# Dense products beside a WKV recurrence: in groups behind every other slot instead of one behind most slots

### What is the reference?

```python
def wkv7_scan(state, inputs, reverse):
    def step(S, xs):
        r, w, k, v, a, b = xs
        sa = jnp.einsum('bhvk,bhk->bhv', S, a)
        S = S * w[:, :, None, :] + sa[..., None] * b[:, :, None, :] + v[..., None] * k[:, :, None, :]
        return S, jnp.einsum('bhvk,bhk->bhv', S, r)
    ...

def even_mixer(...):
    al, rl, kl, vl, wdl, adl, gl = split_even(hl @ w_in)
    ac, rc, kc, vc, wdc, adc, gc = split_even(hc @ w_in)
    for d, reverse in enumerate((False, True)):
        ...
        s_ctx, y_c = wkv7_scan(s0, in_c, reverse)
        _, y_l = wkv7_scan(s_ctx, in_l, reverse)
        ...
    yl = (jnp.concatenate([multiscale_pool(al, pool_w, pool_scale), ol], -1) * jax.nn.silu(gl)) @ w_out
```

### What does the change do?

Dense parts are placed only at odd slots of a round (and at the last slot that may hold any). Their number, their order and the share that is due by each slot are unchanged, so that what was due in an even slot is issued in the next odd one. In the fourth round the counts per slot, from slot 0 on, go from 2 1 2 1 1 2 1 2 1 1 2 0 1 1 0 1 1 0 1 2 ... to 0 3 0 3 0 3 0 3 0 2 0 2 0 2 0 1 0 1 0 3 ...; of its 65 slots 51 hold dense parts before and 31 after, and of all 545 slots 377 before and 231 after.

```diff
         for k in range(room):
-            while done < -(-len(atoms) * sum(share[:k + 1]) // sum(share)):
+            while (k % 2 == 1 or k == room - 1) and done < -(-len(atoms) * sum(share[:k + 1]) // sum(share)):
                 job, bank, part = atoms[done]
                 beside[PERIOD * j + k].append((job, bank, part))
                 if part == 15:
```

### What does the profiler show before the change?

One profiled execution on the slowest core, in us unless ns is written; L12 is line 12 of the kernel. 1 busy time (PEld: TensorE's weight loads), 2 busy tenths in 40 slices (PEclk: granted clock), 3 DMA queues, 4 the chain that ended last, 5 costly groups with the idle time before them and its releaser, 6 DMA issues.

```text
span 4091.0 us, 62093 instructions
## 1 busy us (share of the span) xinstructions
PE 3823.0 (93%) x26512; PEld 2178.4 (53%) x26512; DVE 1673.2 (41%) x4131; ACT 784.4 (19%) x1796; POOL 161.5 (4%) x244
## 2 busy tenths in 40 slices
PE   6999999999989999899898999999998899899997
PEld 2444444444446666674345555555555544368886
DVE  1123333320125666318865645554556411323322
ACT  1212222210022222210002222222222100412211
POOL 0000000000000000000001101110110000000000
PEclk7999999999999999899999999999997899999998
DMA  9223333332223555445660001000100112123332
GB/s 373 112 103 154 155 154 154 155 154 72 82 98 140 190 204 187 163 187 216 246 246 26 34 33 34 34 34 33 34 34 22 63 72 82 34 95 109 114 118 89
DMA packets 76272, 474.53 MB, mean 116 GB/s; under 512 B 7136, under 2 KB 16352, under 8 KB 24800
## 3 DMA queue, kind: packets, MB, share of 16 engines
q1 hardware_dynamic: 50400, 366.34, 24.1%
q0 software_dynamic: 15616, 83.89, 5.6%
q10 hardware_dynamic: 9984, 20.32, 1.4%
HBM read 464.23 MB, written 6.29 MB: 115 GB/s over the span
## 4 chain that ended last, share of the span: by engine, by line
PE 85%; DVE 7%; DMA 3%; ACT 2%; issue 2%; ACTq 0%; DVEq 0%
PE ps L482 56%; PE ps L800 9%; PE ps L531 3%; PE ps L497 3%; PE ps L545 3%; DMA X<-w_in 2%; PE ps L538 1%; DMA ring<-w_in 1%; PE ps L832 1%; DVE PR L1626 1%; ACT H L1012 1%; PE ps L705 1%; PE ps L682 1%; PE ps L684 1%; PE ps L690 1%
## 5 line engine op out<-in xcount | busy, mean ns | idle before, releaser
L482 PE MATMUL ps<-H,ring 128*128 128x512 f32 (+1 forms) x4896 | 1944.3, 537 | 57.0 <-ACT H L1012 30.4
L482 PEld LDWEIGHTS ps<-H,ring 128*128 128x128 f32 x4896 | 896.3, 193 | 727.9 <-issue 605.4
L482 PE MATMUL ps<-Y,ring 128*128 128x256 f32 (+1 forms) x2048 | 665.7, 488 | 0.0
L482 PEld LDWEIGHTS ps<-Y,ring 128*128 128x128 f32 x2048 | 391.6, 191 | 272.2 <-issue 245.2
L1499 DVE SCALAR_TENSOR_TENSOR X<-ps,MOD,X 128x256 f32<-128x256 f32 x96 | 43.5, 481 | 576.0 <-PE ps L482 576.0
L800 PEld LDWEIGHTS ps<-X 64*64 64x64 f32 x4864 | 122.7, 138 | 148.7 <-issue 103.9
L800 PE MATMUL ps<-X 64*64 64x64 f32 x4864 | 152.0, 228 | 28.6 <-issue 20.3
L497 PE MATMUL ps<-ring,SC 128*32 128x512 f32 x896 | 133.6, 677 | 36.7 <-DVE SC L1463 20.7
L974 ACT COPY PT<-ps 128x512 f32<-128x512 f32 (+1 forms) x128 | 68.2, 533 | 322.5 <-PE ps L538 322.5
L1352 DVE TENSOR_REDUCE ST<-ps 128x1 f32<-128x512 f32 (+1 forms) x96 | 57.7, 601 | 153.9 <-PE ps L531 152.0
L545 PEld LDWEIGHTS ps<-PT,VA 128*128 128x128 f32 x640 | 85.2, 192 | 24.2 <-issue 21.5
(11 more groups left out here) (331 smaller groups left out, 4265.0 us busy)
## 6 DMA issues: line engine op xcount, KB each, us to landing
ring<-w_in SPq DMA_DIRECT2D x349, 1024.0 KB, 4.8
X<-w_in POOLq DMA_DIRECT2D x48, 1024.0 KB, 5.1
H<-w_in POOLq DMA_DIRECT2D x32, 1024.0 KB, 8.8
X<-ctx_in ACTq DMA_DIRECT2D x2, 2048.0 KB, 29.6
residual_spill<-X ACTq DMA_DIRECT2D x1, 4096.0 KB, 15.9
X<-residual_spill ACTq DMA_DIRECT2D x1, 4096.0 KB, 12.1
X<-x_in ACTq DMA_DIRECT2D x1, 2048.0 KB, 23.6
out<-X ACTq DMA_DIRECT2D x1, 2048.0 KB, 7.9
```

The costliest lines, as they stand in the source:

```text
L482: ins = pe.matmul(ps[0:m, bank, 0:w], wt[:, k * P:k * P + m], rhs(k), start=k == 0, stop=k == KT - 1)
```

### How long did it take before?

| | before |
|---|---|
| median of 3 runs | 4086.4 us (4086.08 to 4087.51) |
| the profiled execution | 4092.49 us, span 4091.0 us |
| TensorE busy (products) | 3823.0 us, 93% |
| VectorE busy | 1673.2 us, 41% |
| ScalarE busy | 784.4 us, 19% |
| GpSimd busy | 161.5 us, 4% |
| chain that ended last | TensorE 85%, VectorE 7%, DMA 3%, ScalarE 2% |

### What happened to the run time?

New time over old: 1.006, so slower.

The changed kernel takes 4109.19 us (median of five runs, 4104.62 to 4118.82) against 4086.08 us for the kernel before in the same comparison: 1.006 times the time, with a 95% interval of 1.0046 to 1.0075. It is 23 us slower by the medians; the two profiled executions lie 14.4 us apart (spans of 4105.4 and 4091.0 us). The loss lies in the first seven rounds: the first begins 1.5 us later (at 2145.4 against 2143.9 us), and from the start of the eighth and last round to the end the old kernel needs 1002.5 us (4091.0 - 3088.5) and the new one 1001.4 us (4105.4 - 3104.0).

A forecast was written before the change was run, and what follows sets the result against it. TensorE was taken to bound the recurrence; about 4 us per round saved by joining against added waits in empty slots, taken as 5 us net for seven rounds, about 34 us, gave 4120 us, range 4084 to 4156 us.

The forecast's parts named there:

- TensorE bounds the recurrence: Fourth round: TensorE busy for 115.13 of 124 us, about 8.9 us waiting; VectorE, busy for 66 us, has slack on average.
- Joining two parts saves about 0.2 us: Runs of dense parts: one holds TensorE 1.06 us, two 1.91 us; 31 runs of 51 left, returning about 4 us per round.
- Empty slots add waiting: Slots without dense work: a direction waits for its helper, covered only by the other's small products; some 16 us per round.
- The count by phases: Per round, with the other direction's cover and newly filled odd slots: waiting grows only to some 16 us, 3 us net.
- The coarser count: Per round: twenty more empty slots at about 0.6 us each, 12.6 us of added waiting, 8.6 us net.
- 5 us net in each of seven rounds: Net loss taken for each of seven rounds, about 34 us in all; the last round changes little.
- The stretch of 124 us: The fourth round as the prediction read it: TensorE busy for 115.13 of 124 us, about 8.9 us waiting.
- only the shorter copy is waited for: Dense work now behind `up`, which waits for a 0.37 us copy; first-half even slots are `down`, with a 0.69 us addition.
- The path by which the time would have ended lower: Even slots: other direction covers helpers, 146 runs saved at 0.2 us leave 4057 us; chance of over 0.2% faster 0.15.

### Why was the prediction right, and what it left out?

The main cause of the measured time is waiting in slots without dense parts. In slots 0 to 58 of a round at full clock, TensorE's idle time rises from 6.95 to 14.16 us, 7.2 us, and its busy time falls by 2.9 us from joined parts, so that these slots take 4.35 us longer. Over seven rounds without a start at half clock the loss is 30 us (941.28 against 971.12 us, with the thin ends of the rounds filled by copies of a dense part in both kernels). TensorE's clock, which falls to half less often at the round starts of the changed kernel, hides part of that: by the medians 23 us are left (4109.19 against 4086.08 us), and by the two profiled executions 14.4 us. The forecast was 4120 us, 34 us above the time before.

- *TensorE bounds the recurrence, and its waits decide.* Right. VectorE and ScalarE work through the same 66 and 33 us per 59 slots in both kernels; only TensorE's idle time grew.
- *Joining two parts saves about 0.2 us, some 4 us per round.* Right in kind, too large in sum: 2.5 to 2.9 us of TensorE's busy time per round. With eleven runs in slots 0 to 58 cut in two and the same slots left empty, busy time rose by 2.1 us, idle time stayed at 14.17 us, and the kernel took 4127.14 us. So the saving is real, 0.20 us for each joint that is cut again; the 20 joints of the change saved less, about 0.14 us each, and why is open. The Trainium skill, page "TensorEngine Tiling (Array Packing)", section "Key Properties", says that a change of the tiling mode drains TensorE. The small products here use quarters of the array and the dense ones the whole, and the trace agrees in so far as a cut cost 0.20 us; that a drain makes up this cost no run shows.
- *Empty slots add waiting: some 16 us per round where 8.9 us stood.* Right: TensorE's idle time in whole rounds of the changed kernel at full clock is 16.8 us (138.49 us long, busy for 121.69 us). The count by phases said 7.1 us more, and slots 0 to 58 show 7.2 us more. The coarser count, 20 more empty slots at the 0.6 us that one costs before, gave 12.6 us (20 times 8.9/14 us is 12.7 us) and was too large; the 19 new empty slots among slots 0 to 58 cost about 0.4 us each, where the 11 old ones cost 0.6 us.
- *5 us net in each of seven rounds, some 34 us.* This was a choice between the 3 and the 8.6 us of the two counts, and seven times 5 us is 35 us. A full round lost 4.7 us on average at full clock; the first, with fewer dense parts, lost 1.8 us. That the sum comes so near to 30 us is partly luck: the joined parts were put 1 to 1.5 us too high per round, and 5 us lies above the 3 us that the count by phases gave.
- *The stretch of 124 us that was taken for the fourth round* runs from slot 11 of the fifth into the sixth, and a round is some 138 us long. The sum hardly hangs on it: the whole fifth round also has 8.9 us of idle time, and the others from the second to the seventh have 9.1 to 10.2 us.
- *Behind an* `up` *only the shorter copy is waited for, so that the forward `down` phases were the costly ones to leave bare.* Right in kind, with little effect: bare `down` phases cost waits of 0.62 to 0.86 us for the addition, and with the dense parts behind even slots instead, bare `up` phases cost 0.45 and 0.51 us for the copy. That kernel took 4110.64 us, and a round at full clock was 1.1 us shorter. The backward direction, 25 slots behind, then stands the other way round.
- *What the forecast left out: the clock.* In the old kernel's profile six of the seven later rounds begin at a granted clock of half (1.2 GHz), at about 4 us each; in the new one's, two. With the last three slots of a round filled by copies of a dense part, no round of either kernel began at half clock, and the two stood 29.9 us apart (4114.51 and 4084.59 us). So the clock gave back part of a 30 us loss, and the forecast's 34 us was nearer to the loss at equal clock than to the measured 23 us. In the old kernel the clock fell where TensorE waited (in the last six slots of a round it was busy for 12.13 of 14.76 us) and not where these were filled (17.09 of 17.31 us), but it did not fall at every thin end (11.69 of 14.31 us ahead of the seventh round). The Trainium skill, page "TensorE: Matmul & The Clock Gate", section "What's actually happening", says that the clock follows how busy TensorE has been recently; the trace agrees in so far as no filled end was followed by a start at half clock.

The path by which the time would have ended lower, that the other direction's small products cover the waits after all and 29 us are saved, failed on its first half: the idle time doubled.

What stays open is why the changed kernel's rounds begin at half clock less often, although the last three slots are the same work. The slots just ahead of them hold their dense parts in other places, and the start of the round falls at another time; neither was tried by itself. Open too is why rounds of the old kernel with copies differ by up to 2.3 us at full clock: 1.5 us of that are waits with no releaser in the profile.

### What carries over to other kernels?

Fillers between dependent steps are worth the most where each step gets one: grouping them saves the change-over (here about 0.2 us a joint), but steps left bare wait for their helper engine, and here that was more than twice as much per round (7.2 us against 2.9 us). Before pricing such a change, compare stretches at the same granted clock, and more than one of each: a round that begins at half clock differed by 4 us from one that doesn't, nearly as much as the change itself, and rounds of one kernel at full clock differed by up to 2.3 us (135.84 and 138.14 us). Where the end of a round is thin in TensorE work, real work placed there may pay; here only copies were tried, and they neither cost nor gained a measurable time.

### What did the runs show of the hardware that was not expected?

- The granted clock of TensorE fell to half (1.2 GHz) for about 10 us at a time at the end of a round, in whose last six slots TensorE was busy for 12.13 of 14.76 us, with no single wait over 1.45 us. A product at the start of a round then took 1.22 us in place of 0.69 us. Ahead of another round the same slots, with the same waits (busy for 11.69 of 14.31 us), were followed by full clock.
- Work that computes nothing can be free: 42 extra products at the round ends left the old kernel at 4084.59 us against 4089.84 us (0.9989, 0.9976 to 1.0003), as the later starts ran at full clock.
- Runs of one kernel on one chip spread over 23.7 us (4075.90 to 4099.58 us), as wide as the effect under study. The clock goes with it: the mean granted clock was 0.966 in the fastest run and 0.958 in the slowest.
